# A hybrid decoder layer on one core: the first stage's GpSimd work on other engines, modulation rows summed in two buffers, and a last chunk whose first operands are made ahead

## The chip, the cores and the metric

The kernel runs on one core of one Trainium2 chip. A core has five engines that work side by side, each from its own queue: PE (TensorE, the matmuls; its weight loads are shown apart as PEld), DVE (VectorE), ACT (ScalarE), POOL (GpSimd) and SP (SyncE, which here only issues transfers). They hand work to each other by semaphores: an instruction adds to one when it ends, and another engine's queue stands until the count is reached. An engine takes its instructions in the order in which they are written, so whatever stands behind a waiting one waits too. The metric is the time of one execution on the device in microseconds (us).

## What is computed

One decoder layer on 512 tokens of 2048 features, in float32. Cut to what matters here:

```python
c_act = silu(c)
mod = c_act @ w_ada + b_ada                      # 2048 x 12288, one row of c
sh1, sc1, gt1, sh2, sc2, gt2 = split(mod, 6)
h = rms_norm(x, g_pre_mix) * (1 + sc1) + sh1
u_lru, u_gate, q, k, v, f_logit = split(h @ w_in)
# conv, RG-LRU scan, causal attention with forget gates -> y_lru, y_att
y = concat(rms_norm(y_lru), rms_norm(y_att)) @ w_out
x = x + gt1 * rms_norm(y, g_post_mix)
h = rms_norm(x, g_pre_mlp) * (1 + sc2) + sh2
y = square(relu(h @ w_ff1)) @ w_ff2              # 2048 -> 8192 -> 2048
x = x + gt2 * rms_norm(y, g_post_mlp)
```

## The kernel before

**Operands in two parts.** Every float32 operand of a large matmul is split into a high part in the fast format (fp32r) and a low part, the difference. A product is three matmuls: high by low, low by high, high by high. ACT makes the high part (`hi_part`, a copy that rounds), DVE or POOL the low one (`lo_part`, a subtraction). A "unit" is a piece of weights of 128 x 1024, loaded by SP into one of four slots of `raw` and split into one of four slots of `w_hi` and `w_lo`.

**The first stage** makes `h` and multiplies it with the columns of `w_in` for `u_lru` at the same time. ACT squares the four token tiles of x for their norms (`row_rms`), DVE scales each tile, PE turns it (transposes), and ACT copies the turned tile to `xnT` (`copy_turned`). Then eight passes j = 0 to 7 follow, each for 256 features. In a pass:

- SP loads sixteen rows of `w_ada` per partition (scale and shift columns, 512 of them) in four quarters q of 1 MB, two transfers each, into `gst`, and then the units 2j and 2j+1. A quarter is loaded again when its four rows have been used.
- DVE weighs the rows with silu(c) and adds them up in `acc[:, j % 2]` (`start_sums` and `weigh_rows`, L1272 to L1294): sixteen `scalar_tensor_tensor`, each of which waits for the one before, since all add to one accumulator.
- PE adds the 128 partitions by matmuls with a column of ones (`column_job`, L487), DVE reads the result into `A1` and `S1` (`take_start`, L1305 and L1306).
- ACT makes the high part of the modulated features, `h_hi = fp32r(xnT * A1 + S1)` (L890). POOL makes the unrounded value in place (L1750) and `h_lo`, the difference (L1753), for both feature tiles of the pass, after it has made the low part of the odd unit (L1747). DVE makes the low part of the even unit.
- PE multiplies unit 2j into four banks (24 matmuls) and unit 2j+1 into three (18). The column job of pass j+1 stands between these two units in PE's queue.

DVE's queue holds `start_sums(j, 0)`, then `take_start(j - 1)`, then the other three quarters, then `lo_part(2j)` (L1334 to L1340). So what belongs to pass j-1 is taken up after the first four rows of pass j. Behind the eight passes DVE has some 25 small operations for the decay constants (`lam`), and the low parts of units 16 and 17, with which PE goes on. From there to the end of the layer PE's matmuls follow each other nearly without a gap.

**The last chunk.** The MLP's hidden features go in sixteen chunks. In an iteration PE works on `w_ff1` of the next chunk and on fourteen products of the present one (`product`, L767 to L769); DVE adds each product to `y2` in SBUF (L1609). The last chunk has no next one to overlap with: ACT applies relu (`rectify`, L1131) and the square (L1136) to the last hidden features and makes four high operands (`last_operand_high`, L1200) and the high parts of the weights (`last_high`, L1196); DVE makes the low ones (`last_operand_low`, L1666, and `last_low`, L1662), behind the read of the last product. PE then runs four steps e = 0 to 3, 24 matmuls each, for all token tiles (two column groups), and the steps 4 to 7 tile by tile (the other two). For each of the four token tiles DVE then adds the last two column groups to `y2` (L1706), ACT squares them (L1234), DVE multiplies them with the gate row `G2` (L1710), adds the partial sums of squares (L1712), takes the reciprocal of ACT's root (L1697) and ends each half of the row with `x1r = y2 * r + x1r` (`finish`, L1701). SP stores the halves. Beside this, POOL issues the load of `G2` and of the four `x1r` tiles, 5 MB, when the last `w_ff1` piece has been used.

Of the kernel before, what the change touches and what calls it, by code (L numbers as in the profile page):

```python
# [31 lines left out]
def hybrid_layer(nc, x, c, w_ada, b_ada, g_pre_mix, g_post_mix, g_pre_mlp, g_post_mlp, w_in, conv_w, conv_b,  # L32
# [78 lines left out]
    def lo_count(n):  # L111
        return n // 2 + 1 if n < U_LAST else n - 7

    with ExitStack() as ctx:
# [6 lines left out]
        def overlay(*specs):  # L121
# [47 lines left out]
        x1r, G2, junk3 = overlay(("x1r", [P, NT, D], F32), ("G2", [P, D], F32), ("junk3", [P, 2, COLS], F32))  # L169
# [3 lines left out]
            ("pad6", [P, 32 * 256], F32), ("op_lo", [P, 7, 2, 256], F32R), ("u_raw", [P, FT, COLS], F32))  # L173
        gst = [(gst0, gst1)[q // 2][:, q % 2 * 4:q % 2 * 4 + 4] for q in range(4)]
# [3 lines left out]
        def tile_rest(t):  # L178

            return y2[:, t, :].rearrange("p (s r c) -> p s r c", s=2, r=2)[:, :, 1, :]  # L180
# [19 lines left out]
        lo_pool = sem("lo_pool")  # L200
# [5 lines left out]
        gst_used = sem("gst_used")  # L206
# [69 lines left out]
        def _(sp):  # L276
# [6 lines left out]
            def raw_done(kind, n):  # L283

                if kind == "ada":
                    sp.wait_ge(ada_used, n + 1)
                elif n < U_LAST and n % 2:
                    sp.wait_ge(lo_pool, n // 2 + 1)
                else:
                    sp.wait_ge(lo_ready, lo_count(n))  # L290
# [34 lines left out]
            def load_init(m):  # L325

                if m:
                    sp.wait_ge(acc_first, m)
# [18 lines left out]
            def start_quarter(j, q):  # L347
# [4 lines left out]
                if i >= 4:  # L352
                    sp.wait_ge(gst_used, i - 3)
# [80 lines left out]
            for t in range(NT):  # L434
                for half in range(2):
                    sp.wait_ge(out_ready, 2 * t + half + 1)
                    cols = slice(half * (D // 2), (half + 1) * (D // 2))
                    sp.dma_start(out2[t * P:(t + 1) * P, cols], x1r[:, t, cols]).then_inc(stored, 16)
# [4 lines left out]
        def _(pe):  # L443
            def unit_ready(n):
                if n < U_LAST and n % 2:
                    pe.wait_ge(lo_pool, n // 2 + 1)
                else:
                    pe.wait_ge(lo_ready, lo_count(n))
# [24 lines left out]
            def sums_ready(m):  # L473

                if m < 8:
                    pe.wait_ge(gst_used, 4 * (m + 1))
# [46 lines left out]
            for j in range(8):  # L523
                for n, group, blocks in ((2 * j, SET_P, range(4)), (2 * j + 1, SET_Q, range(3))):
# [292 lines left out]
            for t in range(NT):  # L817
# [5 lines left out]
                last.then_inc(out_tile, 1)  # L823
# [3 lines left out]
        def _(act):  # L827
# [1065 lines left out]
```

## Time and profile before

| | us |
|---|---|
| median of 3 runs | 2231.93 (2231.49 to 2233.23) |
| the profiled execution, its time | 2231.94 |
| its span, first to last instruction | 2229.5 |
| PE busy | 2128.8 (95%) |
| PE weight loads busy | 1694.0 (76%) |
| DVE busy | 1619.8 (73%) |
| ACT busy | 799.9 (36%) |
| POOL busy | 163.8 (7%) |
| moved by DMA | 321.42 MB, mean 144 GB/s |

The page cuts the span into 40 slices of 55.7 us. PE's busy tenths read 3, 7, 7 and then 9 in every slice up to the last, which reads 7; DVE's read 7, 9, 9, 8 in the first four; DMA's 9, 8, 7, 5. POOL is busy in the first slices (3, 4, 4, 1) and hardly after. The granted clock of TensorE reads 8, 8, 8 and then 9 or more in tenths of full speed. A busy share is an average; the rows below are taken from the stretches that the change touches.

### The profile page before, as it was taken

What the parts mean: (1) busy time and instruction counts of PE and PEld (TensorE: products, weight loads), DVE (VectorE), ACT (ScalarE), POOL (GpSimd) and SP (SyncE); (2) the same over time, 40 slices, a digit from 0 to 9 for tenths busy, and PEclk for the clock granted to TensorE, in tenths of its full rate; (3) what the DMA queues carried; (4) which work ended last, traced back from release to release, by engine and by line L of the source; (5) the groups of instructions that cost most, each with busy time, mean ns of one, the idle gap of its engine ahead of it and who ended that gap; (6) DMA issues with size and microseconds to landing.
All of it is one profiled execution on the core that took longest, in us unless ns stands there. A gap on an engine that the chain in (4) does not pass through costs nothing.

```text
span 2229.5 us, 25155 instructions
## 1 busy us (share of the span) xinstructions
PE 2128.8 (95%) x9081; PEld 1694.0 (76%) x9081; DVE 1619.8 (73%) x1777; ACT 799.9 (36%) x1024; POOL 163.8 (7%) x145
## 2 busy tenths in 40 slices
PE   3779999999999999999999999999999999999997
PEld 3557778887777777787787787787787787787876
DVE  7998597868685665766766867767767767767756
ACT  4113622222454244433433433333433333433432
POOL 3441140000021000000000000000000000000000
PEclk8889999999999999999999999999999999999999
DMA  9875457876435653323223323323233223223333
GB/s 331 285 244 157 148 158 259 292 270 200 155 119 179 222 204 95 95 85 123 94 85 114 102 85 104 104 92 103 95 101 105 94 88 119 94 85 113 104 126 138
DMA packets 178461, 321.42 MB, mean 144 GB/s; under 512 B 12600, under 2 KB 47528, under 8 KB 176096
## 3 DMA queue, kind: packets, MB, share of 16 engines
q1 hardware_dynamic: 172576, 303.12, 41.7%
q0 software_dynamic: 3568, 16.95, 2.2%
q10 hardware_dynamic: 2256, 0.53, 0.1%
q8 instruction: 38, 0.62, 0.1%
q14 instruction: 23, 0.19, 0.0%
HBM read 312.15 MB, written 8.42 MB: 144 GB/s over the span
## 4 chain that ended last, share of the span: by engine, by line
PE 69%; DVE 18%; issue 7%; ACT 5%; DVEq 0%; ACTq 0%; DMA 0%
PE pair L743 9%; PE pair L745 9%; PE pair L744 9%; DVE acc L1282 7%; PE pair L767 7%; PE pair L768 7%; PE pair L769 7%; PE bank L458 4%; PE bank L460 4%; PE bank L459 4%; PE bank L470 3%; PE bank L468 3%; PE bank L469 3%; ACT w_hi L1124 2%; DVE op_lo L1576 2%
## 5 line engine op out<-in xcount | busy, mean ns | idle before, releaser
L1609 DVE TENSOR_TENSOR yg<-yg,pair 128x1024 f32<-128x1024 f32 x240 | 289.8, 1218 | 317.1 <-PE pair L769 317.1
L743 PE MATMUL pair<-h_hi,w_lo 128*128 128x512 f32 x1024 | 406.2, 397 | 5.1 <-issue 5.1
L745 PE MATMUL pair<-h_hi,w_hi 128*128 128x512 f32 x1024 | 405.5, 396 | 0.0
L744 PE MATMUL pair<-h_lo,w_hi 128*128 128x512 f32 x1024 | 405.1, 396 | 0.0
L767 PE MATMUL pair<-w_hi,op_lo 128*128 128x512 f32 x840 | 334.0, 398 | 4.2 <-DVE op_lo L1576 4.1
L768 PE MATMUL pair<-w_lo,op_hi 128*128 128x512 f32 x840 | 333.4, 397 | 0.0
L769 PE MATMUL pair<-w_hi,op_hi 128*128 128x512 f32 x840 | 332.5, 396 | 0.0
L743 PEld LDWEIGHTS pair<-h_hi,w_lo 128*128 128x128 f32 x1024 | 192.4, 188 | 52.2 <-issue 5.9
L745 PEld LDWEIGHTS pair<-h_hi,w_hi 128*128 128x128 f32 x1024 | 192.7, 188 | 47.1
L744 PEld LDWEIGHTS pair<-h_lo,w_hi 128*128 128x128 f32 x1024 | 192.7, 188 | 46.7 <-issue 0.2
L458 PE MATMUL bank<-h_hi,w_lo 128*128 128x512 f32 x512 | 214.3, 419 | 14.2 <-POOL h_lo L1753 10.7
L841 ACT ACTIVATE w_hi<-raw 128x1024 fp32r<-128x1024 f32 x114 | 120.7, 1060 | 293.4 <-DMA raw<-in_w_in_dram 182.8
L1096 ACT ACTIVATE w_hi<-w_raw 128x1024 fp32r<-128x1024 f32 x128 | 135.3, 1057 | 235.4 <-PE pair L745 235.4
L1253 DVE TENSOR_TENSOR w_lo<-raw,w_hi 128x1024 fp32r<-128x1024 f32 x106 | 139.2, 1314 | 104.2 <-ACT w_hi L841 103.0
L459 PE MATMUL bank<-h_lo,w_hi 128*128 128x512 f32 x512 | 209.0, 408 | 0.0
L460 PE MATMUL bank<-h_hi,w_hi 128*128 128x512 f32 x512 | 208.5, 407 | 0.0
L1282 DVE SCALAR_TENSOR_TENSOR acc<-raw,cc,acc 128x512 f32<-128x512 f32 x240 | 191.4, 798 | 13.9 <-DMA raw<-in_w_ada_dram 8.3
L767 PEld LDWEIGHTS pair<-w_hi,op_lo 128*128 128x128 f32 x840 | 158.1, 188 | 49.0 <-issue 10.7
L769 PEld LDWEIGHTS pair<-w_hi,op_hi 128*128 128x128 f32 x840 | 158.4, 189 | 38.3
L768 PEld LDWEIGHTS pair<-w_lo,op_hi 128*128 128x128 f32 x840 | 158.1, 188 | 37.9
L1124 ACT ACTIVATE w_hi<-raw 128x1024 fp32r<-128x1024 f32 x120 | 126.5, 1054 | 146.6 <-PE pair L769 146.6
L1551 DVE TENSOR_TENSOR w_lo<-raw,w_hi 128x1024 fp32r<-128x1024 f32 x120 | 146.5, 1221 | 38.9 <-ACT w_hi L1124 38.9
(255 smaller groups left out, 2866.7 us busy)
## 6 DMA issues: line engine op xcount, KB each, us to landing
raw<-in_w_ada_dram SPq DMA_DIRECT2D x128, 512.0 KB, 4.7
w_raw<-in_w_ff_dram SPq DMA_DIRECT2D x128, 512.0 KB, 3.8
raw<-in_w_ff_dram SPq DMA_DIRECT2D x128, 512.0 KB, 4.5
raw<-in_w_in_dram SPq DMA_DIRECT2D x82, 512.0 KB, 4.8
gst<-in_w_ada_dram SPq DMA_DIRECT2D x64, 512.0 KB, 6.0
raw<-in_w_out_dram SPq DMA_DIRECT2D x32, 512.0 KB, 3.9
x_tok<-in_x_dram SPq DMA_DIRECT2D x4, 1024.0 KB, 8.4
xr<-in_x_dram POOLq DMA_DIRECT2D x4, 1024.0 KB, 7.1
```

The costliest lines, as they stand in the source:

```text
L458: pe.matmul(b[:, :], lo[:, cols], act_hi[:, kt, :], start=(kt == 0), stop=False)
L459: pe.matmul(b[:, :], hi[:, cols], act_lo[:, kt, :], start=False, stop=False)
L460: last = pe.matmul(b[:, :], hi[:, cols], act_hi[:, kt, :], start=False, stop=(kt == n_kt - 1))
L743: pe.matmul(b, lo[:, cols], h_hi[:, kt, :], start=(kt == 0), stop=False)
L744: pe.matmul(b, hi[:, cols], h_lo[:, kt, :], start=False, stop=False)
L745: last = pe.matmul(b, hi[:, cols], h_hi[:, kt, :], start=False, stop=(kt == KT - 1))
L767: pe.matmul(bank[:, tt, :], op_lo[:, i, k, tok], hi, start=(fresh and k == 0), stop=False, skip_group_check=True)
L768: pe.matmul(bank[:, tt, :], op_hi[:, i, k, tok], lo, start=False, stop=False, skip_group_check=True)
L769: last = pe.matmul(bank[:, tt, :], op_hi[:, i, k, tok], hi, start=False, stop=(k == 1), skip_group_check=True)
L1124: act.activation(w_hi[:, n % 2], src, ACT.Copy).then_inc(w2_hi, 1)
L1282: ins = dve.scalar_tensor_tensor(a, row, cc[:, 2, k:k + 1], a if k else acc_init[:, :], ALU.mult, ALU.add)
L1609: dve.tensor_tensor(y, y, pairs[2 + (i + r) % 2][:, :, :], ALU.subtract if i == 6 else ALU.add).then_inc(product_read, 1)
```

## The change

1. The order of the start on ACT: the four `row_rms` first, then the four `copy_turned`. POOL's two memsets of the gate weights wait for the last scaled tile in place of the last square.
2. POOL leaves the first stage's passes. The low part of every odd unit is DVE's (`lo_count` and the waits follow); the unrounded modulated value is a second activation of ACT behind each `h_hi`; `h_lo` is DVE's (`h_low`).
3. The rows of a pass go in turn into two accumulators, `acc[:, j % 2]` and `acc_odd` (the memory of `sq`). The first odd row is a plain scaling. Each row waits for the row before the last; when all sixteen are done, one `tensor_tensor` adds the accumulators. The loads' waits count single rows (`row_added`), PE's column job waits for `sums_added`.
4. The order of a pass on DVE: four quarters, even low part, `take_start(j)`, odd low part, two `h_low`. On PE the column job of pass j+1 stands behind both units of pass j.
5. The last chunk: on ACT `last_high(0)` comes ahead of the rectifies, and the first two high operands need only the first square. On DVE `last_low(0)` moves ahead of the read of product 12, and the first two low operands ahead of the read of product 13 (the last).
6. The closing goes by quarter rows: PE signals each of a tile's two column groups, DVE closes each (`close_rest`: add, then the gate's product into a buffer `gated`), ACT squares each; the sums of squares of a tile are four numbers; `finish` takes the known half and the new half of a tile; the stores take the same column groups.

Core of the diff:

```diff
-        return n // 2 + 1 if n < U_LAST else n - 7
+        return n + 1
...
@@ sync: start_quarter
                 if i >= 4:
-                    sp.wait_ge(gst_used, i - 3)
+                    sp.wait_ge(row_added, 4 * (i - 3))
...
@@ tensor: the passes
                     last.then_inc(unit_used, 1)
-                    if n == 2 * j and j + 1 < 8:
-                        pe.wait_ge(mod_read, j + 1)
-                        column_job(j + 1, banks[7])
+                if j + 1 < 8:
+                    pe.wait_ge(mod_read, j + 1)
+                    column_job(j + 1, banks[7])
...
-                last.then_inc(out_tile, 1)
+                    if e % 2:
+                        last.then_inc(out_tile, 1)
...
@@ scalar
-            row_rms(0)
-            row_rms(1)
-            for t in range(2, NT):
+            for t in range(NT):
                 row_rms(t)
-                copy_turned(t - 2)
-            copy_turned(NT - 2)
-            copy_turned(NT - 1)
+            for t in range(NT):
+                copy_turned(t)
...
                                    scale=A1[:, kt:kt + 1]).then_inc(h_hi_ready, 1)
+                    act.activation(xnT[:, kt, :], xnT[:, kt, :], ACT.Identity, bias=S1[:, kt:kt + 1],
+                                   scale=A1[:, kt:kt + 1]).then_inc(h_sum, 1)
...
+            last_high(0)
             rectify((LAST, 0), 0)
             rectify((LAST, 0), 1)
             square_u((LAST, 0), 0)
-            last_high(0)
-            square_u((LAST, 0), 1)
-            act.wait_ge(u_done, 2 * CHUNKS)
+            act.wait_ge(u_done, 2 * CHUNKS - 1)
             last_operand_high(A11, u_block(A11))
             last_operand_high(S_1, u_raw[:, 0:2, 256:512])
+            square_u((LAST, 0), 1)
+            last_high(1)
+            act.wait_ge(u_done, 2 * CHUNKS)
             last_operand_high(A12, u_block(A12))
             last_operand_high(A22, u_block(A22))
...
@@ vector: start_sums
+                even, odd = acc[:, j % 2, :], acc_odd[:, :]
+                for r in range(4):
+                    k, row = 4 * q + r, gst[q][:, r].rearrange("p a b -> p (a b)")
...
+                        ins = dve.scalar_tensor_tensor(even, row, c_k, acc_init[:, :], ALU.mult, ALU.add)
+                    elif k == 1:
+                        if j:
+                            dve.wait_ge(sums_added, j)
+                        ins = dve.tensor_scalar(odd, row, c_k, None, ALU.mult)
+                    else:
+                        dve.wait_ge(row_added, 16 * j + k - 1)
+                        a = odd if k % 2 else even
+                        ins = dve.scalar_tensor_tensor(a, row, c_k, a, ALU.mult, ALU.add)
+                    ins.then_inc(row_added, 1)
+                if q == 3:
+                    dve.wait_ge(row_added, 16 * (j + 1))
+                    dve.tensor_tensor(even, even, odd, ALU.add).then_inc(sums_added, 1)
...
+            def h_low(kt):
+                dve.wait_ge(h_hi_ready, kt + 1)
+                dve.wait_ge(h_sum, kt + 1)
+                dve.tensor_tensor(h_lo[:, kt, :], xnT[:, kt, :], h_hi[:, kt, :].bitcast(F32), ALU.subtract).then_inc(h_lo_ready, 1)
...
             for j in range(8):
-                start_sums(j, 0)
-                if j:
-                    take_start(j - 1)
-                for q in range(1, 4):
+                for q in range(4):
                     start_sums(j, q)
                 lo_part(2 * j)
-            take_start(7)
+                take_start(j)
+                lo_part(2 * j + 1)
+                for kt in (2 * j, 2 * j + 1):
+                    h_low(kt)
...
+                    if last and n == PRODUCTS - 2:
+                        last_low(0)
+                    if last and n == PRODUCTS - 1:
+                        last_operand_low(0, A11, u_block(A11))
+                        last_operand_low(1, S_1, u_raw[:, 0:2, 256:512])
                     read_product((ck, 0), n, first)
...
+            def close_rest(t, r):
+                dve.wait_ge(out_tile, 2 * t + r + 1)
+                dve.tensor_tensor(rest(t, r), rest(t, r), pairs[t][:, r, :], ALU.add).then_inc(y2_done, 1)
+                dve.wait_ge(y2_done, 4 + 2 * t + r + 1)
+                cols = slice(LAST_COLS[2 + r] * COLS, (LAST_COLS[2 + r] + 1) * COLS)
+                dve.tensor_tensor(gated[:, t % 2, r, :], rest(t, r), G2[:, cols], ALU.mult).then_inc(y2_gated, 1)
...
             for t in range(NT):
...
+                close_rest(t, 0)
                 if t:
+                    scale_known(t - 1)
                     finish(t - 1, 0)
...
                     finish(t - 1, 1)
+                close_rest(t, 1)
+                dve.wait_ge(f_ssq, 8 + 2 * t + 2)
+                dve.tensor_reduce(stat[:, FR + t:FR + t + 1], stat[:, FS + 4 * t:FS + 4 * t + 4], AX, ALU.add).then_inc(fin_sum, 1)
+            scale_known(NT - 1)
             finish(NT - 1, 0)
             finish(NT - 1, 1)
...
@@ gpsimd
-            pool.wait_ge(x_ssq, NT)
+            pool.wait_ge(x_scaled, NT)
...
-            for j in range(8):
-                slot, _, s = unit(2 * j + 1)
-                pool.wait_ge(hi_ready, 2 * j + 2)
-                pool.tensor_tensor(w_lo[:, s], raw[:, slot], w_hi[:, s].bitcast(F32), ALU.subtract).then_inc(lo_pool, 1)
-                for kt in (2 * j, 2 * j + 1):
...
```

## Rows read from the trace of the kernel before

**Rows 1.** Window: us; PE, PEld, DVE, ACT, POOL busy (count); PEclk, DMA share, GB/s.

```profile
110.15:128.80 18.65, 13.97 (x50) 10.86 (x51) 18.05 (x20) 3.65 (x4) 8.36 (x5) 0.84 0.87 282
```

**Rows 2.** Timeline of DVE, 108 to 130 us: start, length, line, operation.

```profile
110.08 1.22 DVE L1253 TENSOR_TENSOR w_lo<-raw,w_hi 128x1024 fp32r<-128x1024 f32 x1
...
114.36 0.16 DVE L1305 SCALAR_TENSOR_TENSOR A<-bank,vcol 128x2 f32<-128x2 f32 x1
...
128.72 1.22 DVE L1253 TENSOR_TENSOR w_lo<-raw,w_hi 128x1024 fp32r<-128x1024 f32 x1
```

**Rows 3.** Chain that ended last, 108 to 130 us: start, length, what.

```profile
121.97 2.78 DVE acc L1282
...
125.57 0.76 DVE acc L1282
```

**Rows 4.** Timeline of POOL, 120 to 124 us.

```profile
121.35 2.85 POOL L1747 TENSOR_TENSOR w_lo<-raw,w_hi 128x1024 fp32r<-128x1024 f32 x1
```

**Rows 5.** DVE later in the kernel: two timeline rows, one group by shape.

```profile
589.95 2.74 DVE L1394 SCALAR_TENSOR_TENSOR yl_lo<-hs,vcol,yl_hi 128x512 fp32r<-128x512 f32 x4
...
2197.85 2.49 DVE L1638 TENSOR_TENSOR yg<-yg,G 128x512 f32<-128x512 f32 x4
...
L1419 DVE TENSOR_SCALAR LP<-LP,stat 128x512 f32<-128x512 f32 x8 | 3.8, 480 | 0.0
```

**Rows 6.** Timeline of ACT, 108 to 130 us.

```profile
114.75 1.52 ACT L890 ACTIVATE h_hi<-xnT,S,A 128x512 fp32r<-128x512 f32 x2 [13.71 <-DVE S L1306]
```

**Rows 7.** Timeline of PE, 54 to 96 us: column jobs, and first matmuls at a clock.

```profile
55.63 0.77 PE L458 MATMUL bank<-h_hi,w_lo 128*128 128x512 f32 x1
...
61.67 0.40 PE L460 MATMUL bank<-h_hi,w_hi 128*128 128x512 f32 x1
...
72.95 1.84 PE L487 MATMUL bank<-ones,acc 128*128 128x1 f32 x8 [4.32 <-DVE acc L1282]
...
91.57 1.19 PE L487 MATMUL bank<-ones,acc 128*128 128x1 f32 x8 [4.31 <-DVE acc L1282]
...
95.74 0.40 PE L459 MATMUL bank<-h_lo,w_hi 128*128 128x512 f32 x1
```

**Rows 8.** Window 52 to 54 us, and timeline of ACT, 45 to 48.

```profile
52.00:54.00 2.00, 0.00 (x0) 0.00 (x0) 1.93 (x3) 0.00 (x0) 0.00 (x0) 1.00 1.10 349
...
46.35 1.06 ACT L841 ACTIVATE w_hi<-raw 128x1024 fp32r<-128x1024 f32 x1 [4.70 <-DMA raw<-in_w_in_dram]
```

**Rows 9.** Chain that ended last, 2173 to 2177 us: steps of PE.

```profile
2173.64 0.43 PE pair L803
...
2176.38 0.24 PE pair L804
```

**Rows 10.** Timeline of ACT, 130 to 200 us.

```profile
183.47 3.54 ACT L894 ACTIVATE ut<-bank 128x512 f32<-128x512 f32 x7 [3.10 <-PE bank L460]
```

**Rows 11.** Timelines of PE, ACT and DVE, 2150 to 2176 us.

```profile
2171.59 0.76 PE L802 MATMUL pair<-w_hi,op_lo 128*128 128x512 f32 x1 [3.74 <-DVE op_lo L1666]
...
2162.28 1.94 ACT L1131 ACTIVATE u_raw<-pair 128x1024 f32<-128x1024 f32 x2 [4.49 <-PE pair L745]
...
2167.09 2.19 ACT L1200 ACTIVATE op_hi<-u_raw 128x512 fp32r<-128x512 f32 x4
...
2165.09 1.22 DVE L1609 TENSOR_TENSOR yg<-yg,pair 128x1024 f32<-128x1024 f32 x1 [4.94 <-PE pair L769]
```

**Rows 12.** Timelines of DVE and ACT, 2201 to 2227 us: the closing.

```profile
2205.32 1.22 DVE L1706 TENSOR_TENSOR yg<-yg,pair 128x1024 f32<-128x1024 f32 x1
...
2213.88 1.22 DVE L1706 TENSOR_TENSOR yg<-yg,pair 128x1024 f32<-128x1024 f32 x1
...
2218.80 1.22 DVE L1706 TENSOR_TENSOR yg<-yg,pair 128x1024 f32<-128x1024 f32 x1
...
2223.91 2.48 DVE L1701 SCALAR_TENSOR_TENSOR x1r<-yg,stat,x1r 128x1024 f32<-128x1024 f32 x2
...
2201.51 0.63 ACT L1220 ACTIVATE junk<-yg 128x512 f32<-128x512 f32 x1 [4.83 <-DVE yg L1673]
```

More of the change, by code:

```diff
@@ L176, in hybrid_layer, with tile_cols, rest @@
         w2_x = acc[:, :, :].rearrange("p a b -> p (a b)")
-        def tile_rest(t):
-            return y2[:, t, :].rearrange("p (s r c) -> p s r c", s=2, r=2)[:, :, 1, :]
+        def tile_cols(rows, t, part):
+            return rows[:, t, :].rearrange("p (s r c) -> p s r c", s=2, r=2)[:, :, part, :]
+        def rest(t, r):
+            return y2[:, t, LAST_COLS[2 + r] * COLS:(LAST_COLS[2 + r] + 1) * COLS]
         def u_block(i):
@@ L434, in _ @@
             for t in range(NT):
[L435 to L438, printed above, removed]
+                for part in range(2):
+                    sp.wait_ge(out_ready, 2 * t + part + 1)
+                    dst = out2[t * P:(t + 1) * P, :].rearrange("p (s r c) -> p s r c", s=2, r=2)[:, :, part, :]
+                    sp.dma_start(dst, tile_cols(x1r, t, part)).then_inc(stored, 16)
             sp.wait_ge(stored, 16 * 2 * NT)
@@ L444, in unit_ready @@
             def unit_ready(n):
[L445 to L448, printed above, removed]
+                pe.wait_ge(lo_ready, lo_count(n))
             def w_tile(slot, k, width=COLS):
@@ L475, in sums_ready @@
                 if m < 8:
[L476 removed]
+                    pe.wait_ge(sums_added, m + 1)
                 else:
@@ L1170, in iteration, with last_high @@
                         w2_high((ck, 1), 1)
+            def last_high(e):
+                which = LAST_ORDER[e % 4]
+                act.wait_ge(w2_in[which], LAST * 32 + 16 * (e // 4 + 1))
+                if e < 2:
+                    act.wait_ge(w1_used, LAST * 8 + 7 + e)
+                elif e < 4:
+                    act.wait_ge(product_done, LAST * PRODUCTS - 3 + e)
+                else:
+                    act.wait_ge(unit_done, e - 3)
+                act.activation(w_hi[:, (2, 3, 0, 1)[e % 4]], raw[:, which], ACT.Copy).then_inc(w2_hi, 1)
             for kt in range(KT):
@@ L1183, in _ @@
             iteration(CHUNKS - 2, last=True)
-            def last_high(e):
-                which = LAST_ORDER[e % 4]
-                act.wait_ge(w2_in[which], LAST * 32 + 16 * (e // 4 + 1))
-                if e < 2:
-                    act.wait_ge(w1_used, LAST * 8 + 7 + e)
-                elif e < 4:
-                    act.wait_ge(product_done, LAST * PRODUCTS - 3 + e)
-                else:
-                    act.wait_ge(unit_done, e - 3)
-                act.activation(w_hi[:, (2, 3, 0, 1)[e % 4]], raw[:, which], ACT.Copy).then_inc(w2_hi, 1)
             def last_operand_high(i, src):
@@ L1231, in _ @@
             for t in range(NT):
-                act.wait_ge(y2_done, 4 + t + 1)
-                act.wait_ge(f_ssq, 8 + t)
-                act.activation(junk3[:, :, :], tile_rest(t), ACT.Square, accum_out=stat[:, FS + 4 * t + 2:FS + 4 * t + 3]).then_inc(f_ssq, 1)
+                for r in range(2):
+                    act.wait_ge(y2_done, 4 + 2 * t + r + 1)
+                    act.wait_ge(f_ssq, 8 + 2 * t + r)
+                    act.activation(junk3[:, 0, :], rest(t, r), ACT.Square,
+                                   accum_out=stat[:, FS + 4 * t + 2 + r:FS + 4 * t + 3 + r]).then_inc(f_ssq, 1)
                 act.wait_ge(fin_sum, t + 1)
@@ L1673, in add_out @@
                     dve.tensor_tensor(y, y, pairs[g % 2 * 2 + th][:, :, :], ALU.add).then_inc(y2_done, 1)
-            last_low(0)
-            last_operand_low(0, A11, u_block(A11))
-            last_operand_low(1, S_1, u_raw[:, 0:2, 256:512])
             last_operand_low(2, A12, u_block(A12))
@@ new lines, in scale_known, with finish @@
+            def scale_known(t):
+                dve.wait_ge(fin_std, t + 1)
+                step(dve.reciprocal(stat[:, FR + t:FR + t + 1], stat[:, FR + t:FR + t + 1]))
+                dve.wait_ge(x1r_in, 16 * NT)
+            def finish(t, part):
+                dve.wait_ge(y2_gated, (t + 5, 8 + 2 * t + 2)[part])
+                out_cols = tile_cols(x1r, t, part)
+                src = (tile_cols(y2, t, 0), gated[:, t % 2])[part]
+                dve.scalar_tensor_tensor(out_cols, src, stat[:, FR + t:FR + t + 1], out_cols,
```

66 lines of the change are left out of this document (26 added, 40 removed).

## The prediction

> **What bounds the kernel now.** I read the slices of the page first: PE is busy nine tenths or more in every slice but the first four and the last. So only two places can give time: the first stage (some 183 us, until the last of its sixteen units of matmuls ends [rows 10]) and the last chunk (the final 60 us). Everything between is PE's, and is expected only to move as a block.
>
> Inside the first stage the window over one pass j [rows 1] shows DVE at 18.05 of 18.65 us, PE at 13.97, POOL at 8.36, DMA at 282 GB/s: DVE sets the pace. The DVE timeline [rows 2] gives the period: the low part of the pass's even unit starts at 110.08 and again at 128.72, so 18.64 us. Less 1.1 for that low part and 0.3 for take_start, 17.2 are left for the sixteen weighted rows. The chain [rows 3] shows why it is so much. A row alone takes 0.76 us and, with a gap of 0.03 since it waits for the same accumulator, starts 0.79 after the one before; but five rows of a pass last longer, and the longest, 2.78 us from 121.97, lies beside POOL's subtraction of 2.85 us from 121.35 [rows 4]. Sixteen clean rows would be 12.6 us, so 4.6 us a pass go to POOL's company.
>
> **The first stage, part by part.** POOL's work goes away: with it the 4.6 us. What it did comes to other engines. DVE gets the odd unit's low part and two h_low; ACT gets the second modulation.
>
> *Rows.* With two accumulators a row waits for the row before the last. The same operation with nothing to wait for is shown once: four in 2.74 us, each 0.75 [rows 5], so one starts 0.66 us after the other. Bounds: 0.66 and 0.79; I take 0.66, because the operation, its shape and its per-partition scalar are the same. The one row that becomes a plain scaling lies near 0.48 [rows 5]. The added sum of the two accumulators is one tensor_tensor; four of these take 2.49 us [rows 5], so 0.60 in a sequence, 0.69 alone. Rows to finished sum: 15 x 0.66 + 0.48 + 0.12 (waiting out the last row) + 0.69 = 11.2 us.
>
> The Trainium skill speaks against this part: "VectorE: DVE Perf Modes", section "The DRAIN you can't avoid", says that the next operation does not start until the pipe is empty, and that leaving the semaphores out does not avoid that. By it the rows would stay 0.79 apart and the added sum would be pure cost: the time of the first rival below, 2220 in place of 2210. The four operations named above do not agree (0.66).
>
> *The new loop.* In the kernel before, take_start of one pass hid behind the rows of the next, as did all that followed it. Now it stands in DVE's queue before the next pass's rows, and so do the odd low part and the two h_low. So the period is a chain through four engines. From the finished sum: the column job on PE (1.19 to 1.84 us [rows 7]; during it DVE makes the even low part, 1.2 us [rows 2]); take_start 0.35 (two operations of 0.16 with their gaps); four activations on ACT in place of two, the two taking 1.52 us, so 0.81 + 3 x 0.71 = 2.94 [rows 6]; the odd low part lies beside these; the second h_low follows them at 0.61; handovers 4 x 0.05 to 0.1. That is 5.3 us with a warm column job, 6.0 with a cold one. Period: 11.2 + 5.3 to 6.0 = 16.5 to 17.2 us; I take **16.7**, as PE will have just come from matmuls.
>
> *Does anything else bind at 16.7?* DVE's own work is 10.4 + 0.1 + 0.6 + 2 x 1.14 + 0.35 + 2 x 0.61 = 15.0: no. DMA moves 5.24 MB a pass (eight transfers of 512 KB for the rows, two for the units); where it was full it gave 349 GB/s [rows 8], so 15.0 us: no, but near. PE has 42 matmuls a pass; after each pause they run at 1.2 GHz for a while and then at 2.4, 0.43 and 0.235 us apart (two steps of the chain show 0.43 and 0.24 [rows 9]): the slow part lasted 3 to 6.0 us in the eight bursts of the stage (shortest from 92.7 to 95.74, longest from 55.63 to 61.67 [rows 7]), which makes a burst 42 x 0.235 + 1.4 to 2.7 = 11.3 to 12.6 us. It starts at the first h_low, 3.9 us after the finished sum (1.2 us before DVE goes on to the next rows), and the next finished sum comes 12.8 us later. PE is done 0.2 to 1.5 us before it: not binding, but with little cover.
>
> *The start.* Sums of pass 0 can begin earlier: the four copies that lay before the fourth square come after it, and POOL's two memsets move from beside DVE's scaling of the fourth tile onto the first rows. By the length of four copies (0.5 us each by estimate, half of the 1.06 that an activation of twice the columns takes [rows 8]) that is worth some 2 us, but it is covered. Pass 1 needs rows that came late: DMA was full without a break then, and the unit queued behind these rows on SP landed at 46.35 [rows 8], so the last quarter at about 45.0, whatever DVE does. With its four rows and the sum, 2.65 + 0.8, sum 1 ends at **48.5**, and DVE's own path (pass 0 at 30 to 31, plus 16.7) at 47.5. Of the orders moved past queues, two memsets come later on POOL, with ACT's gate-weight loads behind them, which issue some us later anyway; SP's waits are for rows that end earlier than now.
>
> *The end.* Sum 7 at 48.5 + 6 x 16.7 = 148.7; PE starts the last two units 3.9 later, 11.7 for the 42 matmuls: **164.3** (range of the period and of the burst: 163 to 168). Before, these ended at 183.4: ACT's first copy of u, released by PE, stands at 183.47 [rows 10]. Gain 19.1; I take 18.8 for handovers. Behind it DVE has its 25 small lambda operations (6 us) and the low parts of units 16 and 17; these end 13 to 14 us after sum 7, when PE needs the first at 15.6: hidden by 2 us, and a late one would cost at most that.
>
> **The last chunk.** After the last product, at 2167.85, PE stands 3.74 us [rows 11], then runs six matmuls 0.43 us apart: 6 x 0.19 = 1.2 more are lost to the low clock. After the change the first operands are made ahead. From ACT's rectify at 2162.28 [rows 11]: two rectifies and a square 2.95, two op_hi 0.63 and 0.52 (four take 2.19), so S_1's is there at 2166.4. DVE makes the two low operands behind product 12's read (2165.09 to 2166.2 [rows 11]): 2167.5 with the second. PE needs them at 2167.7. That fits by 0.2 us; if it is late by 1 us, PE waits that long, and a pause that short need not cost the clock. The moved last_high(0) and last_low(0) lie at 2157.8 and 2160.1, in idle time of both engines (4.49 us ahead of ACT's rectify, 4.94 ahead of DVE's read), and SP's next load for the last chunk goes out 10 us earlier with them, ahead of POOL's big loads. PE then has 96 matmuls before the token tiles, without a stop: **5.0 us** earlier.
>
> But the closing is DVE's, not PE's: the add of two tiles in turn is 4.92 us apart there, with no idle time of DVE ahead of it [rows 12]. After the change a tile has, in DVE's order: two closings, each an add of 0.69, a wait for itself and a product of 0.61 (1.33); the wait for ACT's square of the second half, 0.87 from the add's end by estimate (0.63 for the square [rows 12], the rest for its accumulator's read and two handovers), of which 0.2 are left open; the reduction; 0.19 for the reciprocal; two finishes of 1.2 (two take 2.48 [rows 12]). Sum **5.57 against 4.92**. One closing and three such periods, then root, reciprocal and two finishes: 2.97 + 16.7 + 0.7 + 2.5 = 22.9, where before first add to last finish were 21.1 (2205.32 to 2223.91 + 2.48). So 1.8 us are given back. Bounds 0 (products shorter beside ACT) and 3. Net of the chunk: **3.2 us**.
>
> **Sum.** 18.8 + 3.2 = 22.0 us from the profiled execution of 2231.94 (span 2229.5, about 2.4 lie around it; its time equals the median 2231.93 of the three runs). 2231.9 - 22.0 = **2210**.
>
> **Rivals.**
> - *The rows don't overlap* and stay 0.79 apart. For it: each row still has a wait on a semaphore, which the four free operations [rows 5] may not show; against it: their 0.66. Then 15 x 0.79 + 0.48 + 0.72 = 13.0, period 18.5, sum 7 at 48.5 + 111 = 159.5, last unit 175.1; gain 8.3 + 3.2: **2220**.
> - *PE stays at 1.2 GHz through its bursts* and ends slower. The burst is then 42 x 0.427 = 17.9 us, it starts 4.6 us after its sum, with a cold column job, and the period is 22.5. The last unit would end at 30.7 + 7 x 22.5 + 4.6 + 17.9 = 211, 27 us late; with the chunk's gain **2256**. It decides from a burst of about 15 us on, that is 27 slow matmuls in 42. For it: pauses of 4 us are followed by the low level each time, and the new pause (column job, take_start, two activations, h_low) is as long. Against it: all eight bursts came to 2.4 GHz within 6.0 us.
> - *DMA becomes the bound.* Were the 282 GB/s of rows 1 all it gives, a pass would take 18.6 us: gain 8 + 3, **2221**. Against it: that is what DVE asked for, at a DMA share of 0.87, where the full window had 349 at 1.10 [rows 8].
> - *The first operands miss their time* (part of the change does nothing): 5 us of the chunk's gain go and its longer closing stays: **2215**.
>
> **How the numbers follow.** Forecast 0.70 (2204 to 2217: period 16.3 to 17.3, closing 0 to 3), rows apart 0.09, DMA 0.07, operands late 0.08, PE slow 0.06. Range: below, period 16.2 and a closing that costs nothing, 2203; above, the rivals at 2220 to 2222. A measurement tells about 0.2% (4.5 us) from no change. Faster needs less than 2227.5: all cases but the slow PE, 0.94, less 0.02 for a stall that I don't see. The slow PE and that stall split: same 0.03 (slow in part), slower 0.05.
>
> **What would show it.** Right: no POOL rows between 21 and 180 us; rows 0.66 apart in two accumulators; period of a pass 16.5 to 17.2, with DVE idle some 1.5 us of it before h_low; ACT's first copy of u near 165; PE from its last product to the next matmul without a pause; tiles 5.6 us apart on DVE. Wrong: rows 0.76 long and 0.79 apart; PE waiting for nothing and DVE's take_start waiting for PE's column job by more than 2 us; DVE waiting for the row loads in passes 2 to 7; the granted clock of PE at half through whole bursts.

## The result, and the profile after

The changed kernel takes 2208.47 us in the median (2207.5 to 2211.58) against 2232.1 us, a ratio of 0.9899 [0.9888, 0.9911]. The prediction was 2210, faster. Its profiled execution took 2207.5 us with a span of 2205.7, so 23.8 us of span are gone from 2229.5. Two places gave them, and nothing else moved: ACT's first copy of `u` comes 20.41 us earlier (rows 10 had 183.47), ACT's rectify of the last chunk 20.44 us earlier (2162.28 in rows 11), and from that rectify to the end of the span it is 63.86 us where it was 67.22.

The page's first part (engine, busy us, share, instructions) and its slices for PE and the granted clock:

```profile
PE 2123.3 (96%) x9081; PEld 1691.1 (77%) x9081; DVE 1597.2 (72%) x1817; ACT 812.3 (37%) x1048; POOL 99.1 (4%) x105
...
PE   4889999999999989999999999999999999999997
...
PEclk8889999999999999999999999999999999999999
```

POOL has lost 65 us of work and DVE 23, though DVE took over some of POOL's. PE's first slices read 4, 8, 8 where they read 3, 7, 7.

Two whole passes of the first stage as windows, from one `take_start` to the next (columns as in rows 1):

```profile
66.87:83.25 16.38, 12.42 (x50) 9.82 (x50) 15.00 (x24) 5.05 (x6) 0.00 (x0) 0.90 1.09 355
...
99.63:116.02 16.39, 13.04 (x50) 10.28 (x50) 15.00 (x24) 5.05 (x6) 0.00 (x0) 0.79 0.99 326
```

A pass has 16.38 us instead of 18.64 [rows 2], and DVE is idle for 1.4 of them. The DVE timeline of one pass shows what it is made of:

```profile
70.90 0.75 DVE L1310 SCALAR_TENSOR_TENSOR acc<-gst,cc,acc_init 128x512 f32<-128x512 f32 x1
71.56 0.48 DVE L1314 TENSOR_SCALAR sq<-gst,cc 128x512 f32<-128x512 f32 x1
71.96 0.75 DVE L1318 SCALAR_TENSOR_TENSOR acc<-gst,cc,acc 128x512 f32<-128x512 f32 x1
72.62 0.75 DVE L1318 SCALAR_TENSOR_TENSOR sq<-gst,cc,sq 128x512 f32<-128x512 f32 x1
...
80.57 0.75 DVE L1318 SCALAR_TENSOR_TENSOR sq<-gst,cc,sq 128x512 f32<-128x512 f32 x1
81.35 0.69 DVE L1322 TENSOR_TENSOR acc<-acc,sq 128x512 f32<-128x512 f32 x1
81.96 1.22 DVE L1260 TENSOR_TENSOR w_lo<-raw,w_hi 128x1024 fp32r<-128x1024 f32 x1
83.25 0.16 DVE L1333 SCALAR_TENSOR_TENSOR A<-bank,vcol 128x2 f32<-128x2 f32 x1
...
85.26 0.69 DVE L1364 TENSOR_TENSOR h_lo<-xnT,h_hi 128x512 fp32r<-128x512 f32 x1 [0.53 <-ACT xnT L893]
86.67 0.69 DVE L1364 TENSOR_TENSOR h_lo<-xnT,h_hi 128x512 fp32r<-128x512 f32 x1 [0.72 <-ACT xnT L893]
87.28 0.75 DVE L1310 SCALAR_TENSOR_TENSOR acc<-gst,cc,acc_init 128x512 f32<-128x512 f32 x1
```

From 71.96 to 80.57 are thirteen steps: 0.66 us each, every row 0.75 long, none stretched (rows 3 had one of 2.78). `take_start` at 83.25 follows the low part without a wait. Then DVE waits 0.53 and 0.72 us for ACT's second activation of each feature tile, as it does in every pass.

PE over the same pass: the column job, then the first matmul of the burst, the last slow one, the first quick one.

```profile
82.19 1.02 PE L490 MATMUL bank<-ones,acc 128*128 128x1 f32 x8 [1.07 <-DVE acc L1322]
86.09 0.59 PE L461 MATMUL bank<-h_hi,w_lo 128*128 128x512 f32 x1 [2.88 <-DVE h_lo L1364]
...
89.47 0.50 PE L463 MATMUL bank<-h_hi,w_hi 128*128 128x512 f32 x1
89.81 0.39 PE L461 MATMUL bank<-h_hi,w_lo 128*128 128x512 f32 x1
```

And the waits of the whole stage, 30 to 160 us (who waited for whom: us in total, times, longest):

```profile
PE bank L490 <- DVE acc L1322: 9.0, 6, 5.6
...
DVE h_lo L1364 <- ACT xnT L893: 9.9, 16, 0.7
...
DVE acc L1318 <- DMA gst<-in_w_ada_dram: 1.0, 2, 0.8
DVE A L1333 <- PE bank L490: 0.9, 1, 0.9
```

PE waits for the finished sum in pass 0, which has no burst ahead of it, and in five of the seven later passes, so its burst fits; DVE waits 1.0 us in all for the row loads, and once, in pass 0, for a column job. The stage ends at (ACT's timeline):

```profile
163.06 3.54 ACT L897 ACTIVATE ut<-bank 128x512 f32<-128x512 f32 x7 [3.10 <-PE bank L463]
```

The last chunk, from the timelines of ACT, DVE and PE:

```profile
2141.84 1.94 ACT L1134 ACTIVATE u_raw<-pair 128x1024 f32<-128x1024 f32 x2 [3.55 <-PE pair L748]
...
2144.76 1.16 ACT L1203 ACTIVATE op_hi<-u_raw 128x512 fp32r<-128x512 f32 x2
...
2145.79 1.29 DVE L1652 TENSOR_TENSOR op_lo<-u_raw,op_hi 128x512 fp32r<-128x512 f32 x2
...
2147.03 0.39 PE L772 MATMUL pair<-w_hi,op_hi 128*128 128x512 f32 x1
2147.26 0.45 PE L805 MATMUL pair<-w_hi,op_lo 128*128 128x512 f32 x1
```

The two low operands end at 2147.08, PE's last product starts at 2147.03 and the first matmul on them at 2147.26: the 3.74 us of rows 11 are gone, and the margin is the 0.2 us of the prediction. The closing on DVE (first add of each tile, and the end):

```profile
2179.67 0.68 DVE L1731 TENSOR_TENSOR yg<-yg,pair 128x512 f32<-128x512 f32 x1
...
2186.45 0.68 DVE L1731 TENSOR_TENSOR yg<-yg,pair 128x512 f32<-128x512 f32 x1
...
2191.91 0.68 DVE L1731 TENSOR_TENSOR yg<-yg,pair 128x512 f32<-128x512 f32 x1
...
2197.36 0.68 DVE L1731 TENSOR_TENSOR yg<-yg,pair 128x512 f32<-128x512 f32 x1
...
2200.75 1.28 DVE L1747 SCALAR_TENSOR_TENSOR x1r<-gated,stat,x1r 128x1024 f32<-128x1024 f32 x1
```

The tiles are 5.46 us apart, where rows 12 have 4.92.

### The profile page after: what moved, and what is told of

Its sections match the earlier page's. It is cut to its first block, busy times and chain, and to the rows that moved or that the text cites. A ratio compares the mean times of both kernels' runs of the same rounds, so it can differ in the third digit from the quotient of the medians.

```text
span 2205.7 us, 25192 instructions
## 1 busy us (share of the span) xinstructions
PE 2123.3 (96%) x9081; PEld 1691.1 (77%) x9081; DVE 1597.2 (72%) x1817; ACT 812.3 (37%) x1048; POOL 99.1 (4%) x105
## 3 DMA queue, kind: packets, MB, share of 16 engines
q10 hardware_dynamic: 2256, 0.53, 0.1%
## 4 chain that ended last, share of the span: by engine, by line
PE 71%; DVE 14%; issue 7%; ACT 5%; DMA 1%; DVEq 0%; ACTq 0%; SPq 0%
PE pair L746 9%; PE pair L748 9%; PE pair L747 9%; PE pair L770 7%; PE pair L771 7%; PE pair L772 7%; PE bank L461 4%; PE bank L463 4%; PE bank L462 4%; PE bank L471 3%; PE bank L473 3%; PE bank L472 3%; ACT w_hi L1127 2%; DVE op_lo L1609 2%; DVE w_lo L1564 1%
## 5 line engine op out<-in xcount | busy, mean ns | idle before, releaser
L1260 DVE TENSOR_TENSOR w_lo<-raw,w_hi 128x1024 fp32r<-128x1024 f32 x114 | 148.8, 1306 | 100.3 <-ACT w_hi L845 99.5
L1127 ACT ACTIVATE w_hi<-raw 128x1024 fp32r<-128x1024 f32 x120 | 126.5, 1054 | 146.8 <-PE pair L772 146.8
L1584 DVE TENSOR_TENSOR w_lo<-raw,w_hi 128x1024 fp32r<-128x1024 f32 x120 | 146.5, 1221 | 38.8 <-ACT w_hi L1127 38.8
```

The costliest lines, as they stand in the source:

```text
L1127: act.activation(w_hi[:, n % 2], src, ACT.Copy).then_inc(w2_hi, 1)
```

## The experiments

The theory was that of the prediction: the stage gains because the rows overlap in two accumulators and because POOL's company stretched them; the loop then is a chain through four engines; the chunk gains at PE and gives part of it back in the closing. Three marks in each trace (one profiled execution of each kernel) tell the parts apart without the drift of the long middle: ACT's first copy of `u` (end of the stage), ACT's rectify of the last chunk, and the end of the span. Each ratio is taken against runs of the kernel before made beside it: their median was 2232.1 us for the changed kernel, 2231.27 for e1, e2, e3 and e5, and 2231.02 for the others.

| kernel | median us (range) | ratio to before | first copy of u | rectify to end of span |
|---|---|---|---|---|
| before | 2231.93 | 1 | 183.47 | 67.22 |
| changed | 2208.47 (2207.5–2211.58) | 0.9899 [0.9888, 0.9911] | 163.06 | 63.86 |
| e1 stage only | 2214.61 (2211.61–2215.27) | 0.9929 [0.9912, 0.9945] | 164.27 | 68.72 |
| e2 chunk only | 2227.11 (2223.57–2229.84) | 0.9979 [0.9969, 0.9988] | 183.22 | 63.82 |
| e3 one accumulator | 2219.35 (2217.87–2222.49) | 0.9951 [0.9935, 0.9968] | 175.25 | 63.79 |
| e4 POOL stays | 2221.69 (2219.69–2221.89) | 0.9959 [0.9945, 0.9973] | 173.30 | 67.23 |
| e5 old closing | 2205.78 (2204.76–2207.89) | 0.9889 [0.9872, 0.9905] | 164.05 | 62.00 |
| e6 interleaved | 2204.74 (2204.11–2204.97) | 0.9887 [0.987, 0.9903] | 159.29 | 63.81 |
| e7 both | 2200.75 (2199.8–2202.41) | 0.987 [0.9853, 0.9886] | 160.43 | 62.02 |
| e8 old start | 2207.51 (2206.69–2207.71) | 0.9899 [0.9882, 0.9915] | 163.31 | 63.82 |

**e1 and e2: the two halves.** The kernel before with parts 1 to 4 of the change (e1), and with parts 5 and 6 (e2). Against the changed kernel e1 takes back, at its core:

```diff
-            last_high(0)
             rectify((LAST, 0), 0)
...
-                    if last and n == PRODUCTS - 2:
-                        last_low(0)
-                    if last and n == PRODUCTS - 1:
-                        last_operand_low(0, A11, u_block(A11))
-                        last_operand_low(1, S_1, u_raw[:, 0:2, 256:512])
...
-                close_rest(t, 0)
```

and e2 takes back the passes:

```diff
-                for q in range(4):
+                start_sums(j, 0)
+                if j:
+                    take_start(j - 1)
+                for q in range(1, 4):
                     start_sums(j, q)
                 lo_part(2 * j)
-                take_start(j)
-                lo_part(2 * j + 1)
-                for kt in (2 * j, 2 * j + 1):
-                    h_low(kt)
```

> Parts 1 to 4 of the change alone; the last chunk and the closing as before. Theory (two separate gains): the stage gives its 20.4 us in full, ACT's first copy of u at 163 us, and the pause of 3.7 us ahead of the last chunk stays: 2232.1 - 20.4 = 2211.7 us. Rival (the chunk's part gives nothing of its own, the closing eats it): 2208.5, as the changed kernel.

> Parts 5 and 6 alone; the first stage as before. Theory: no pause of PE ahead of the last chunk, the closing's first add 5.2 us earlier, of which the longer closing takes 1.3 and the last store 0.5: 2232.1 - 3.4 = 2228.7 us. Rival (the closing by quarter rows costs nothing): 2226.9.

The times alone don't decide: e1's 2214.61 is 2.9 us above its theory (2211.7), and e2's 2227.11 lies nearer its rival (2226.9) than its theory (2228.7), with a spread of 6 us. By the marks e1 brings the first copy 19.20 us forward and e2 shortens the end by 3.40, as its theory has it; e5 below settles the rival, that the longer closing costs nothing. The two halves are independent: e2's stage is that of before (183.22), and 19.20 + 3.40 = 22.6 of the changed kernel's 23.8. But e1's end is 1.5 us *longer* than before's, with the same code and the same pause. Its PE timeline shows why:

```profile
2150.39 0.76 PE L809 MATMUL pair<-w_hi,op_lo 128*128 128x512 f32 x1 [3.74 <-DVE op_lo L1698]
...
2156.07 0.59 PE L810 MATMUL pair<-w_lo,op_hi 128*128 128x512 f32 x1
2156.50 0.40 PE L811 MATMUL pair<-w_hi,op_hi 128*128 128x512 f32 x1
```

After the same 3.74 us pause PE ran fourteen matmuls at 1.2 GHz here (granted clock 0.50 from 2150.4 to 2156.0, then 1.00); in rows 11's stretch of before there were six. So what the removed pause is worth varies by execution: eight slow matmuls more, 0.19 us each, are the 1.5 us.

**e3: one accumulator.** The changed kernel with all rows in one buffer again; POOL's work stays with DVE and ACT.

```diff
-                    elif k == 1:
-                        ins = dve.tensor_scalar(odd, row, c_k, None, ALU.mult)
                     else:
-                        dve.wait_ge(row_added, 16 * j + k - 1)
-                        a = odd if k % 2 else even
-                        ins = dve.scalar_tensor_tensor(a, row, c_k, a, ALU.mult, ALU.add)
+                        dve.wait_ge(row_added, 16 * j + k)
+                        ins = dve.scalar_tensor_tensor(even, row, c_k, even, ALU.mult, ALU.add)
                     ins.then_inc(row_added, 1)
-                if q == 3:
-                    dve.tensor_tensor(even, even, odd, ALU.add).then_inc(sums_added, 1)
```

> The changed kernel with one accumulator: each of the sixteen rows waits for the row before, and there is no sum of two. Theory (the two accumulators shorten a row from 0.79 to 0.66 us): rows to finished sum 12.6 in place of 11.15 us, period of a pass 17.8 in place of 16.4, ACT's first copy of u near 172, 2217.5 us. Rival (a row takes as long with one accumulator, only POOL's leaving counts, and the added sum is cost): 2208.5 - 8 x 0.6 = 2204.

It came out at 2219.35, where 2217.5 was expected and 2204 by the rival: the rival is out. The first copy of `u`, at 175.25, is 3.3 us later than expected. The DVE timeline has the rows of a pass as one group, then the low part, and `take_start`, which waits here:

```profile
93.03 11.98 DVE L1313 SCALAR_TENSOR_TENSOR acc<-gst,cc,acc 128x512 f32<-128x512 f32 x15
104.93 1.22 DVE L1260 TENSOR_TENSOR w_lo<-raw,w_hi 128x1024 fp32r<-128x1024 f32 x1
106.55 0.16 DVE L1325 SCALAR_TENSOR_TENSOR A<-bank,vcol 128x2 f32<-128x2 f32 x1 [0.40 <-PE bank L490]
```

Fifteen rows take 11.98 us, 0.79 to 0.80 each. From the first row (92.25) to the low part it is 12.68 us; in the changed kernel 11.06 (70.90 to 81.96), the added sum included. So two accumulators are worth 1.62 us a pass on DVE. `take_start` also waits for the column job in four of the seven later passes, by 0.15 to 0.89 us (1.6 in all): after the longer pauses of PE that job took up to 1.84 us, where it took 1.02 in all of these passes of the changed kernel. These waits were not in the expectation. The stage ends 12.2 us later.

This also answers the rule of the Trainium skill that the prediction weighed ("VectorE: DVE Perf Modes", section "The DRAIN you can't avoid"). The prediction took up only half of it: the same section adds that a next operation that is not held starts earlier. The trace agrees with that: rows that don't wait for the one just before start 0.66 us apart, each with a semaphore wait, though each lasts 0.75.

**e4: POOL stays.** The kernel before, with the two accumulators and nothing else.

```diff
-                weigh_rows(j, 4 * q, [gst[q][:, r].rearrange("p a b -> p (a b)") for r in range(4)], gst_used, 4 * j + q + 1)
+                even, odd = acc[:, j % 2, :], acc_odd[:, :]
...
+                        dve.wait_ge(row_added, 16 * j + k - 1)
+                        a = odd if k % 2 else even
+                        ins = dve.scalar_tensor_tensor(a, row, c_k, a, ALU.mult, ALU.add)
...
+                    dve.tensor_tensor(even, even, odd, ALU.add).then_inc(sums_added, 1)
```

> The kernel before with the two accumulators alone: POOL keeps its work of the first stage, and the order of a pass stays as before. Theory (five rows of a pass are held up beside POOL for as long as POOL works, whatever their accumulator): only the other eleven rows get 0.13 us shorter, less 0.6 for the sum of two: 0.8 us a pass, ACT's first copy of u near 177.5, 2226.5 us. Rival 1 (what the held-up rows lose was the wait for each other, too): 2 us a pass, 2218. Rival 2 (POOL's 8.4 us grow in turn and take it back): 2232.

It took 2221.69, between theory and rival; the period is 17.38 us, 1.26 less than before. The DVE timeline beside POOL's work:

```profile
92.57 0.75 DVE L1324 SCALAR_TENSOR_TENSOR sq<-gst,cc,sq 128x512 f32<-128x512 f32 x1
93.23 1.10 DVE L1324 SCALAR_TENSOR_TENSOR acc<-gst,cc,acc 128x512 f32<-128x512 f32 x1
94.26 1.75 DVE L1324 SCALAR_TENSOR_TENSOR sq<-gst,cc,sq 128x512 f32<-128x512 f32 x1
...
99.33 2.88 DVE L1324 SCALAR_TENSOR_TENSOR sq<-gst,cc,sq 128x512 f32<-128x512 f32 x1
102.13 0.74 DVE L1324 SCALAR_TENSOR_TENSOR acc<-gst,cc,acc 128x512 f32<-128x512 f32 x1
```

From 93.23 to 102.13 lie six rows: 8.90 us where six free ones take 3.97. So POOL's company costs 4.9 us a pass here (4.6 before), and the second accumulator does not shrink it. What the rows themselves save is 15 steps of 0.13 and the scaling, 2.3 us; the sum and its wait take 0.73 back and the company 0.3. By the marks the stage ends 10.17 us earlier. Of this 4.3 are there at the first sum, whose rows start 1.0 earlier and end before POOL's first subtraction begins; 0.9 is lost again up to the third, where DVE waits for loads; five periods of 1.26 give 6.3, and the last column job (1.21 us, 1.84 before) the rest. The one accumulator without POOL (e3) gives 8.22 us. Each half of the stage's edit alone is thus worth 8 to 10 us, 18.4 of the 20.4 that both give together. The new order of a pass (part 4) is in e3's half; it was not tried alone.

**e5: old closing.** The changed kernel with the tile's closing of before (one add, one product and one reduction for both column groups).

```diff
-                close_rest(t, 0)
+                dve.wait_ge(out_tile, t + 1)
+                dve.tensor_tensor(tile_rest(t), tile_rest(t), pairs[t][:, :, :], ALU.add).then_inc(y2_done, 1)
...
-                close_rest(t, 1)
-                dve.wait_ge(f_ssq, 8 + 2 * t + 2)
```

> The changed kernel with the closing of the kernel before (part 6 undone, part 5 kept). Theory (the closing is bound by DVE's own work, 4.92 us a tile in one piece and 5.46 in quarter rows): the same first add, the last finish 1.3 us earlier after it, the last store 0.5 earlier: 2208.5 - 1.8 = 2206.7 us. Rival (quarter rows shorten the way from PE's last matmul to the store): 2210.

It took 2205.78. From rectify to end it is 62.00 us against 63.86, so the new closing costs 1.86 us (1.79 between e6 and e7). Its last finish, from DVE's timeline:

```profile
2199.20 2.48 DVE L1737 SCALAR_TENSOR_TENSOR x1r<-yg,stat,x1r 128x1024 f32<-128x1024 f32 x2
```

It ends 58.88 us after its rectify (2142.80); in the changed kernel that is 60.19. The other 0.55 us lies behind the last finish, in the stores: 3.12 us from its end to the end of the span here, 3.67 in the changed kernel, whose stores go to two separate column groups each. There the eight stores move the same 4.19 MB in 2176 packets and take 3.2 us in the median from issue to landing, here in 1152 packets and 2.7 us. That fits; the stores were not changed alone.

**e6: the next pass's first rows between the steps of the serial part.** In the changed kernel DVE waits 0.53 and 0.72 us for ACT in each pass; here three rows of the next pass stand there, and PE's column job stands between its units again (but for the last).

```diff
-                for kt in (2 * j, 2 * j + 1):
-                    h_low(kt)
+                if j < 7:
+                    start_row(j + 1, 0)
+                h_low(2 * j)
+                if j < 7:
+                    start_row(j + 1, 1)
+                    start_row(j + 1, 2)
+                h_low(2 * j + 1)
...
-                if j + 1 < 8:
+                    if n == (2 * j + 1 if j == 6 else 2 * j) and j + 1 < 8:
```

> The changed kernel with DVE's waits filled: three of the next pass's rows stand between the odd low part and the two h_low, and PE's column job stands between the two units again for all passes but the last. Theory (a pass is a chain through four engines, DVE idle 1.3 us of 16.4): period 15.1, ACT's first copy of u near 154.5, 2208.5 - 8.5 = 2200 us. Rival 1 (DMA, 5.24 MB a pass, binds next): rows wait for loads, period 15.5 to 16, 2203 to 2206. Rival 2 (the chain was not the limit, PE was): period 16.4 as now, 2208.5.

It took 2204.74; the first copy of `u` is at 159.29, 3.8 us earlier than in the changed kernel and 4.8 later than expected. The time lies in the range of rival 1, but rows wait for loads in pass 1 alone (2.6 us, all before 46 us). From the second `take_start` on, the windows from one `take_start` to the next alternate, up to the last pass:

```profile
66.36:81.97 15.61, 13.16 (x51) 10.51 (x51) 14.82 (x23) 5.05 (x6) 0.00 (x0) 0.84 1.09 355
81.97:96.93 14.96, 13.44 (x51) 10.59 (x52) 14.82 (x23) 5.06 (x6) 0.00 (x0) 0.82 1.09 356
```

In the second DVE works 14.82 of 14.96 us: that is its own work, the bound expected. In the first it waits 0.72 us in `take_start` for the column job. PE's timeline shows the column jobs at the end of these two passes:

```profile
80.26 1.68 PE L490 MATMUL bank<-ones,acc 128*128 128x1 f32 x8 [2.45 <-DVE acc L1321]
...
95.87 1.02 PE L490 MATMUL bank<-ones,acc 128*128 128x1 f32 x8 [1.52 <-DVE acc L1321]
```

After a pause of 2.45 us the job takes 1.68 us, after 1.52 it takes 1.02, and the low part that covers it has 1.22. So where PE is done early the next pass can pay for it. The pause alone does not decide it: in e7 the job took 1.02 us after a pause of 2.47 and 1.84 after one of 2.46.

Three things make up the 4.8 us. Pass 1 ends 1.8 later than expected, with its waits for loads and a column job of 1.84 us. The six passes behind it take 92.5 us where 15.1 each were expected, 1.9 more; in the last of them the column job, behind both units again, holds `take_start` up by 1.58. And behind the last `take_start` (143.91) the way to the first copy is 15.4 us, in the changed kernel 14.3 (148.78 to 163.06). PE's timeline shows why, in the first matmul of that burst and the first quick one:

```profile
146.76 0.77 PE L461 MATMUL bank<-h_hi,w_lo 128*128 128x512 f32 x1 [2.89 <-DVE h_lo L1363]
...
152.30 0.39 PE L462 MATMUL bank<-h_lo,w_hi 128*128 128x512 f32 x1
```

The slow part lasts 5.54 us (granted clock 0.50 from 146.8 to 152.0), twelve slow matmuls; after the same pause in the changed kernel it lasts 3.04 (151.63 to 154.67), six of them. Six more at 0.19 us each are the 1.1 us.

**e7: e6 and e5 together.** The edits are those two.

> The interleaved passes together with the closing of the kernel before and the early first operands. Theory: both gains in full, 2200 - 1.8 = 2198 us. Rival (the closing is as good in quarter rows): 2200.

It took 2200.75, which the time alone would give to the rival; but e6, on which both figures were built, had itself come out 4.7 above its own. It is 4.0 us under e6 in the medians and 3.3 in the spans of the profiled executions. By the marks of these the closing gives 1.79, the stage is 1.14 longer, and the middle between first copy and rectify is 2.65 shorter (1977.15 us against 1979.80), where no code differs. e7 beats both kernels: 0.987 of the time before.

**e8: the start of before.** The changed kernel with ACT's old order of squares and copies, and POOL's memsets behind the last square.

```diff
-            for t in range(NT):
+            row_rms(0)
+            row_rms(1)
+            for t in range(2, NT):
                 row_rms(t)
-            for t in range(NT):
-                copy_turned(t)
+                copy_turned(t - 2)
+            copy_turned(NT - 2)
+            copy_turned(NT - 1)
...
-            pool.wait_ge(x_scaled, NT)
+            pool.wait_ge(x_ssq, NT)
```

> The changed kernel with the start of the kernel before (part 1 undone). Prediction on record: covered, since pass 1 waits for its row loads: no difference, 2208.5 us. By the changed kernel's trace pass 1 waits only 1.0 us for its loads while the start is 2.3 us earlier: sum 0 at 33.1 in place of 30.9, ACT's first copy of u at 164.4, 2209.8. Rival (not covered at all): 2210.8. The stamps in the trace tell these apart, the time hardly.

It took 2207.51, the time of the changed kernel. Its fourth tile is scaled at 18.42 for 2.42 us, beside the memsets (DVE's timeline; in the changed kernel at 17.40 for 1.29). The second row is the one that waits for the last quarter of pass 1:

```profile
18.42 2.42 DVE L1363 TENSOR_SCALAR x_tok<-x_tok,stat 128x2048 f32<-128x2048 f32 x1
...
45.92 0.75 DVE L1321 SCALAR_TENSOR_TENSOR acc<-gst,cc,acc 128x512 f32<-128x512 f32 x1 [0.21 <-DMA gst<-in_w_ada_dram]
```

The same row in the changed kernel:

```profile
45.80 0.75 DVE L1318 SCALAR_TENSOR_TENSOR acc<-gst,cc,acc 128x512 f32<-128x512 f32 x1 [0.26 <-DMA gst<-in_w_ada_dram]
```

The first row starts 2.1 us later, the first `take_start` 1.0 later (33.91 against 32.89), the second 0.11 (50.59 against 50.48), and the first copy 0.25. The cost expected of it was wrong, and the prediction's "covered" was right: the last rows of pass 1 wait for their load, and start 0.12 us apart where the first rows are 2.1 apart.

## Why the prediction was right

- **Rows.** 0.66 us apart, scaling 0.48, sum 0.69: from 70.90 to 82.04 it is 11.14 us, predicted 11.2. e3 shows that this comes from the accumulators and e4 that POOL's stretching is a cost of its own.
- **The new loop.** From the finished sum to the next row 5.24 us, predicted 5.3 with a warm column job and 6.0 with a cold one. The 16.7 lay between the two ends, 16.5 and 17.2; the warm end holds, since PE pauses only 0 to 1.1 us before the column job in passes 2 to 7, its job (1.02, less than the 1.19 in the sum; one job of the kernel before, at 128.83, took that too) ends within the low part (1.22), and `take_start` does not wait. Hence 16.38.
- **Other bounds.** DVE's own work is 15.00 us a pass and DMA's share is full (1.09, 355 GB/s) only in the early passes, falling to 0.71 in the last; no row waits for a load in passes 2 to 7. There neither binds, as predicted. The rival with DMA at 282 GB/s falls.
- **PE's clock.** After each pause of 2.9 us the slow part lasted 3.0 to 6.4 us (here from 86.09 to 89.81, granted clock 0.53, then 1.00), much as in the bursts of before, and the burst fits into the pass with up to 1.1 us to spare. In passes 2 and 7 PE came to the column job 0.15 us after the sum was there, which the low part covered. The rival at 2256 falls; the cover was thinner than the 0.2 to 1.5 us stated.
- **The start.** Sum 1 ended at 49.27, predicted 48.5 and DMA-bound. The mechanism holds: the row that waits for the last quarter starts at 45.80, 45.91 and 45.92 in the changed kernel, e6 and e8, though the first row of pass 1 starts at 36.92, 34.13 and 37.94. The term that was off is the landing, 45.0 in the sum. Pass 0's column job also held DVE up, by 0.9 us, but without that DVE would have waited longer for this quarter.
- **The stage.** The 16.7 was 0.32 too long six times, 1.9 us, less 0.8 for sum 1: sum 7 ends at 147.57 instead of 148.7. From there to the first copy it is 15.5 us, predicted 15.6. The gain is 20.4, predicted 18.8. Between executions of the same stage (changed, e1, e5, and e8 with its other start) the copy lies from 163.06 to 164.27, so 1.2 us of that difference is no more than what varies.
- **The last chunk.** The first operands fit, with the 0.2 us predicted, and the rival at 2215 falls; PE comes to the closing 5.2 us earlier, predicted 5.0. The closing takes 5.46 us a tile, predicted 5.57; first add to last finish 22.36 us, 1.29 more than before where 1.8 were predicted. But the stores then take 0.55 more, which the prediction did not have: 1.84 given back in all (e5: 1.86), the right sum for two offsetting reasons, which is luck. Net 3.36, predicted 3.2.
- **Sum.** 20.4 + 3.4 = 23.8 of span, and 0.6 less lies around it (1.8 against 2.4): 24.4 in the profiled executions, 22.0 predicted.

## What to carry to other kernels

A row of equal accumulations is worth splitting over two buffers where each step waits for the last one; count what the added sum costs, and take the steps that another engine's operations stretch (here those beside POOL's subtractions) out of the reckoning, since they got no shorter. When a step that hid behind other work is moved into the serial part, write its chain through the engines down: here the column job stayed free only because a subtraction of 1.22 us lay beside it. And a piece of a change that is slower by itself (the closing by quarters, 1.9 us) goes unseen in a change that wins, until it is taken out alone.

## What the runs showed that was not expected

- After the same pause of 3.74 us, at the same place and with the same code, PE ran six matmuls at 1.2 GHz in one execution (before) and fourteen in another (e1), a difference of 1.5 us; after the same pause of 2.9 us ahead of the stage's last burst it ran six (changed) and twelve (e6). What decides it stays open.
- With two accumulators POOL's own operations became longer too. Its first `tensor_scalar` of a pass took 1.14 us in the kernel before; in e4 it took 2.19 (POOL's timeline):

```profile
91.61 2.19 POOL L1784 TENSOR_SCALAR xnT<-xnT,A,S 128x512 f32<-128x512 f32 x1 [7.33 <-ACT h_hi L903]
93.88 1.58 POOL L1787 TENSOR_TENSOR h_lo<-xnT,h_hi 128x512 fp32r<-128x512 f32 x1
```

  Beside it DVE ran rows of 0.75, unstretched; the stretched ones are the row that was running when the subtraction of two tensors starts (93.23, 1.10) and the next (94.26, 1.75). So in these rows POOL's operation with one tensor input is slowed beside DVE, and its operation with two inputs slows DVE.
- The part from the first copy of `u` to the rectify, some 1980 us that no edit touches, took 1978.7 to 1978.8 us in seven of the ten profiled executions, and 1976.8, 1977.2 and 1979.8 in the others (e1, e7, e6). That is nearly as much as the chunk's whole gain, so parts of this size are read from marks near them and not from the total.
